# Other weights for dealing a top-k search out beside a projection

**Profile.** How to read it: one execution, slowest core, us unless ns; L and a number is a source line. 1 busy time by engine, 2 the same in 40 slices (tenths; PEclk the granted TensorE clock), 3 DMA queues, 4 the chain that set the end, 5 groups by cost and what they waited for, 6 DMA issues and landing times. The chain is left out here.

```text
span 4478.2 us, 52241 instructions
## 1 busy us (share of the span) xinstructions
PE 3913.8 (87%) x19882; PEld 3191.5 (71%) x19882; DVE 2178.8 (49%) x4270; ACT 1549.6 (35%) x2446; POOL 653.2 (15%) x530
## 2 busy tenths in 40 slices
PE   7778887898859877888888887989999999979999
PEld 4445454455448556787777776889999999958787
DVE  5528988988953485333433333344444444420200
ACT  2115555665735323333333332132222222221211
POOL 0000000000000003222222220011111111124443
PEclk9889998999969678798998888999999999989999
DMA  2242221121142201110111004312121111154433
GB/s 93 73 113 69 56 60 49 53 64 34 47 143 84 63 9 46 42 35 27 44 36 30 22 9 158 114 40 57 38 57 38 51 43 46 39 179 150 127 119 108
DMA packets 286955, 298.53 MB, mean 67 GB/s; under 512 B 33711, under 2 KB 231215, under 8 KB 281738
## 3 DMA queue, kind: packets, MB, share of 16 engines
q1 hardware_dynamic: 271278, 256.80, 19.9%
q0 software_dynamic: 2112, 20.97, 1.2%
q10 hardware_dynamic: 13376, 18.25, 1.2%
HBM read 202.15 MB, written 94.10 MB: 66 GB/s over the span
## 5 line engine op out<-in xcount | busy, mean ns | idle before, releaser
L530 PE MATMUL chan_p_g<-ht,chan_w 128*128 128x412 f32 (+1 forms) x1760 | 676.5, 528 | 63.2 <-ACT chan_flat L578 34.1
L935 PE MATMUL up_p_g<-ht_high,up_wh 128*128 128x412 f32 (+1 forms) x1760 | 617.4, 351 | 0.1
L935 PE MATMUL up_p_g<-ht_low,up_wh 128*128 128x412 f32 (+1 forms) x1760 | 615.3, 350 | 0.0
L935 PE MATMUL up_p_g<-ht_high,up_wl 128*128 128x412 f32 (+1 forms) x1760 | 615.1, 350 | 0.0
L530 PEld LDWEIGHTS chan_p_g<-ht,chan_w 128*128 128x128 f32 x1760 | 341.9, 197 | 309.3 <-issue 229.2
L956 ACT ACTIVATE up_pre<-up_p_g 128x412 f32<-128x412 f32 (+1 forms) x220 | 113.2, 515 | 738.0 <-PE up_p_g L935 738.0
L1334 ACT ACTIVATE chan_signed<-chan_sc,chan_trial 128x512 bf16<-128x512 f32 (+6 forms) x224 | 304.9, 1361 | 148.5 <-DVE chan_trial L1389 127.8
L935 PEld LDWEIGHTS up_p_g<-ht_high,up_wh 128*128 128x128 f32 x1760 | 331.5, 188 | 1.7 <-POOL up_wl L992 0.5
L935 PEld LDWEIGHTS up_p_g<-ht_low,up_wh 128*128 128x128 f32 x1760 | 331.4, 188 | 1.2
L935 PEld LDWEIGHTS up_p_g<-ht_high,up_wl 128*128 128x128 f32 x1760 | 331.1, 188 | 0.5
L1024 DVE TENSOR_SCALAR up_acc<-up_pre,up_taps 128x2048 f32<-128x2048 f32 x44 | 59.3, 1347 | 557.4 <-ACT up_pre L956 557.4
(11 more groups left out here) (557 smaller groups left out, 7127.5 us busy)
## 6 DMA issues: line engine op xcount, KB each, us to landing
down_a<-scratch_act SPq DMA_DIRECT2D x88, 512.0 KB, 3.7
scratch_act<-up_acc SPq DMA_DIRECT2D x22, 1028.0 KB, 5.2
up_w<-in_w_up SPq DMA_DIRECT2D x44, 512.0 KB, 6.4
chan_iq<-scratch_iq SPq DMA_DIRECT2D x28, 512.0 KB, 7.2
scratch_qkv<-chan_acc SPq DMA_DIRECT2D x12, 1028.0 KB, 4.6
mid_raw<-scratch_qkv SPq DMA_DIRECT2D x16, 768.0 KB, 5.4
chan_w<-in_w_in SPq DMA_DIRECT2D x22, 512.0 KB, 4.5
proj_x<-in_x_prompt SPq DMA_DIRECT2D x16, 512.0 KB, 3.6
```

Source lines behind the costliest of these rows:

```text
L530: last = pe.matmul(p_g[u % BANKS][:, 0:cols.stop - cols.start], weights[:, k, :], K.ht[:, k, cols], start=(k == 0), stop=(k == KD - 1))
L935: last = pe.matmul(p_g[u][:, 0:cols.stop - cols.start], wp[s][:, k, :], hp[:, k, cols], start=(k == 0 and m == 0), stop=(k == KD - 1 and m ...
```

**Starting point.**

- median of three executions: 4493.49 us
- the profiled execution, its own time: 4479.46 us
- span of the profiled execution: 4478.2 us
- PE, DVE, ACT busy in the span: 87%, 49%, 35%
- the stage with `Select` in it: about 300 to 1263 us of the span
- granted TensorE clock, mean of the span: 0.914 of full

**Reference program.**

```python
proj = jnp.einsum('btd,de->bte', h, w_in[l])
qkv, z, a, b, dq, dk, dv, iq, ik, iw = jnp.split(proj, SPLIT_POINTS, axis=-1)
# causal_dwconv, four taps, on qkv
y = xx[:, 0:t, :] * w[0]
for j in range(1, width):
    y = y + xx[:, j:j + t, :] * w[j]
# dsa_attend: the index score and its top 256
rel = jax.nn.relu(jnp.einsum('bthd,bsd->bths', iq, ik_all))
score = jnp.einsum('bths,bth->bts', rel, iw)
score = jnp.where(k_pos[None, None, :] <= q_pos[None, :, None], score, -jnp.inf)
_, sel = lax.top_k(score, n_sel)
```

**Change tried.** The weight of a score unit goes from `0.2 + 0.55 w` to `0.1 + 0.33 w` (w is its width over 512), so 0.75 becomes 0.43 for a full one. The weights of a bisection step and of a mask stay. A group that has a convolution tap counts 0.7 of a group when the search is dealt out, the others 1.0. No operation is added, removed or resized; the order in which the two streams stand in the engines' programs is another.

```diff
+import itertools
...
     BEGIN = 10
-    share = lambda u, k: ((u - BEGIN) * KD + k) / ((CHUNKS * NG - BEGIN) * KD)
+
+    def room(u):
+
+        n, idx = divmod(u, NG)
+        return 0.7 if n > IQS and idx < 4 and kind(n - 1)[0] == "conv" else 1.0
+    gone = list(itertools.accumulate((room(u) for u in range(CHUNKS * NG)), initial=0.0))
+    share = lambda u, k: (gone[u] - gone[BEGIN] + room(u) * k / KD) / (gone[-1] - gone[BEGIN])
     plain = lambda g: slice(g * WIDTH, min((g + 1) * WIDTH, TOK))
...
-    w_score = staticmethod(lambda t, kc: 0.2 + 0.55 * (min(kc * 512 + 512, (t + 1) * P) - kc * 512) / 512)
+    w_score = staticmethod(lambda t, kc: 0.1 + 0.33 * (min(kc * 512 + 512, (t + 1) * P) - kc * 512) / 512)
     w_step = staticmethod(lambda p: 1.0 + 2.3 * (2 * p + 1) / 16)
     w_mask = staticmethod(lambda t: 1.0 + 12.7 * (t + 1) / 16)
```

**Predicted.** The stage was taken to follow DVE, its work unchanged. Of some 95 us of DVE idle, about 65 lay in the scores and their starts; about half of that, 33 us, would return, giving 4460 us, range 4438 to 4487.

**After the run.** The kernel needs nearly the same time, 0.24% less.

Over 14 executions each the changed kernel takes 4482.50 us (4473.69 to 4490.97) and the kernel before 4493.18 us (4483.4 to 4498.58): a ratio of 0.9976, 95% interval 0.9967 to 0.9985. The change saves 10.7 us. It was forecast to save 33.

The account below looks back on a forecast made before the run.

Parts of the forecast that it names:

- about ten groups leave the scores: Score stretches: with 18 score units a group instead of 10, about ten projection groups move out into the bisection.
- the bisection takes them in: Bisection: DVE needs 6.5 us a group after, 7.2 with a tap, above PE's 5.4, so moved groups fit PE's idle time.
- The feared way to a slower kernel: Bisection: its groups stall behind ACT's signs and silu, PE falls to the low clock, 15 us lost, 4508 us; chance 0.06.
- score stretches become even and give back half of their idle time: Scores: PE 13.1 us against DVE 13.7 a group; about half of some 65 us of DVE idle returns, 33 us.
- lighter groups beside a tap: Dealing of the search: a group carries 7.9 of weight after the change, but 5.5 beside a tap; before, 7.6.
- a term of the sum: Score stretches, from 1075 to 1100 us: 11 us of PE left for 26 score units, 0.42 us each.

**Why the prediction was wrong, and which step of it failed.**

The prediction had the direction and the mechanism: lighter score units send part of the projection from the score stretches, where PE holds DVE up, into the bisection, where PE has room. It mis-sized what comes of it: 33 us were forecast, 10.7 came.

- **That about ten groups leave the scores** held: 27.6 became 17.9, and the scores shrank from 301.4 to 271.5 us.
- **That the bisection takes them in** held. With the masks its DVE idle time went from 34.1 to 37.1 us; it became 21 us longer mostly because convolution taps moved along, 18 us of work that DVE had to do anyway. In the last bisection, from 1150 to 1175 us, PE's busy time rose from 19.27 to 20.64 us and the clock from 0.86 to 1.00, while DVE stayed at 24.5 of 25 us. The feared way to a slower kernel, a bisection that stalls at the low clock, did not come.
- **That score stretches become even and give back half of their idle time** is the step that failed. It set 13.1 us of PE against 13.7 us of DVE for a group and took equal loads for a stage that follows DVE. DVE's idle time in the scores fell from 68.5 to 57.7 us only, 11 us where 33 were asked for. The runs show three things in its place.

First, two PSUM banks. A score unit goes from PE through a relu on ACT to a sum on DVE, and with two banks PE can be only two units ahead of the relu. Whatever comes between the units on any of the three, a projection matmul (0.7 us), an evacuation of it (0.5 us), a tap (2.6 us) or a silu (1.9 us), can then stop the others as soon as this lead is used up. (The three buffers between the relu and the sum were the same in every run; whether they hold anything up is not shown.) With four banks and nothing else changed, the kernel after the change took 4449.1 us, 0.9905 of before; its scores fell from 271.5 to 239.7 us and DVE's idle time in them from 57.7 to 31.3 us. With four banks on both sides the change is worth 21.7 us of the stage, with two banks 8.8 us. In times it is some 26 us, uncertain by about 11, against 10.7. So before the change PE's work and the banks both held the scores up; four banks on the kernel before gained 18.2 us of stage. The change took much of PE's work away, and the two banks kept more than half of the gain: 12.9 us, of which 7.2 by way of the discount, below, and 5.7 from the weights, which alone are worth 15.6 us with two banks and 21.3 with four. This is the main cause of the small result.

Second, the tap discount, half of the change, costs time while there are two banks. Without it the kernel took 4474.3 us (0.9953 of before) and its stage ended 6.8 us earlier; alone it made the kernel before 0.16% slower and its stage 6.1 us longer. The prediction counted only its good side, lighter groups beside a tap, and gave it no price. It moves the first silu, 3.2 us of ACT with its table load, into the score of the third pair; there PE stood still for 3.20 us and DVE for 3.26 us in the changed kernel, and DVE's idle time in that score is 7.4 us higher than without the discount. With four banks the discount costs the stage nothing (1220.5 us with it, 1220.9 us without), but that score still idles 4.2 us more; the other scores make it good. So that the silu is what costs is argued from these rows; it was not moved by itself.

Third, a term of the sum was a little off: a score unit was put at 0.42 us of PE. In full-clock score stretches two units and one projection matmul repeat, here in the trace of the changed kernel (start, us, engine, line, operation):

```profile
1083.61 0.39 PE L1317 MATMUL chan_p_sc<-ik,chan_iq 128*128 128x512 f32 x1
...
1083.80 1.09 ACT L1336 ACTIVATE chan_r<-chan_p_sc 128x512 f32<-128x512 f32 x2 [0.54 <-PE chan_p_sc L1318]
1083.83 0.40 PE L1318 MATMUL chan_p_sc<-ik,chan_iq 128*128 128x512 f32 x1
...
1084.07 0.85 PE L537 MATMUL chan_p_g<-ht,chan_w 128*128 128x412 f32 x2
...
1085.23 0.39 PE L1317 MATMUL chan_p_sc<-ik,chan_iq 128*128 128x512 f32 x1
...
1085.42 1.09 ACT L1336 ACTIVATE chan_r<-chan_p_sc 128x512 f32<-128x512 f32 x2 [0.53 <-PE chan_p_sc L1318]
1085.45 0.40 PE L1318 MATMUL chan_p_sc<-ik,chan_iq 128*128 128x512 f32 x1
1086.06 1.41 DVE L1368 SCALAR_TENSOR_TENSOR chan_sc<-chan_r,chan_iw,chan_sc 128x512 f32<-128x512 f32 x2 [0.65 <-ACT chan_r L1336]
```

One round takes 1085.23 - 1083.61 = 1.62 us. Matmuls that follow each other start 0.22 to 0.24 us apart, so a unit is about 0.47 us of PE, not 0.42, and 2 x 0.47 + 0.69 = 1.63 us is PE's own time, while DVE needs 1.41 us for the two sums. So with two units to a matmul PE still takes 0.2 us more than DVE in a round. That PE's work was not the main limit any more is shown by halving the score weight once more: PE was busy 20 us less in the scores (220.3 us), and the stage gained 5.0 us.

PE's busy share doesn't show how much the banks hold back. In the scores it is 89% after the change (240.1 of 271.5 us), which reads as nearly full; its weight loads are busy 59% (160.2 us), and 65% with four banks (156.4 of 239.7 us). The Trainium skill (Perfetto Trace Analysis, Identifying the Most-Contended Engine) warns that matmul busy time says little of how near TensorE is to its limit and points to the busy share of the weight loads; this case's traces agree in so far as 32 us of score went away without taking any matmul out of the stage. But the share of the weight loads is no reading against 100% here: in the kernel before it was 64% in the scores (192.3 of 301.4 us), and 55% in a stretch with the projection alone and PE busy throughout (13.68 of 25 us, from 425 to 450 us). Of what the forecast still lacks with four banks, 22 us of stage instead of 33 us, no run names one cause; PE's 0.2 us a round and the low clock at the starts of the scores are what the rows show.

**What to carry to other kernels.**

Two loads that sum to the same do not yet overlap: before counting on the idle time of an engine, look at how many units its supplier may be ahead, and compare that lead with the longest instruction in between. When a balance between two streams is tuned by weights, add the buffers first; here two more PSUM banks were worth 33 us on the retuned kernel and 18 us on the kernel before, where the retuning alone was worth 11 us; with them the retuning earned 22 us of the stage and not 9, though still not the 33 us that the sums promised. A change with two halves is run in halves: one of these gained 0.47% and the other cost 0.16%.

**What the runs showed of the hardware.**

A short wait of PE was followed by a lower clock. After 3.20 us without a matmul in the third score, the granted clock was 0.50 in the next 5.3 us, the lower level (1.2 GHz), and two projection records took 1.57 us; after 1.69 us of waiting at the same place, with four banks, it stayed at 1.00 (2.4 GHz). And a score with less projection in it ran at a lower clock: with the score weight halved the second score had a granted clock of 0.71 of full, and took 26.1 us, where the changed kernel had 0.90 and 23.4 us. Its clock was 0.50 in each of the three stretches from 379.3 to 392 us, in which PE was busy 10.7 of 12.7 us; in the changed kernel it was 0.50 from 381.7 to 386 us and 0.98 from there to 390. That the missing work is the cause is not shown.
